# Low parts of the dense weights in place of the raw tiles, with five raw buffers

**Profile.** The page is one execution under the profiler, slowest core; times in us unless marked ns, Lnnn a source line. Parts: engine busy times, 40 slices in busy tenths (PEclk is TensorE's granted clock), DMA queues, the critical chain, the costliest instruction groups (busy, mean ns, idle before and its releaser), DMA issues.

```text
span 1392.6 us, 18177 instructions
## 1 busy us (share of the span) xinstructions
PE 1338.2 (96%) x7137; PEld 721.4 (52%) x7137; DVE 536.2 (39%) x979; ACT 382.0 (27%) x573; POOL 64.1 (5%) x124
## 2 busy tenths in 40 slices
PE   9999999979999999999999999999999999999997
PEld 9899988768898633333333333333333333333332
DVE  5778889866554412222212222221121221212212
ACT  5676677474354401001100100110001100001001
POOL 2000000000600000000000000000000000000000
PEclk9999999999999999999999999999999999999999
DMA  6533555544955999999999999999999999999995
GB/s 224 183 121 122 186 179 181 212 151 164 312 187 226 375 417 430 430 431 430 431 432 433 429 432 432 431 431 432 432 430 432 432 431 431 432 432 431 431 433 246
DMA packets 65632, 481.64 MB, mean 346 GB/s; under 512 B 4912, under 2 KB 5072, under 8 KB 41008
## 3 DMA queue, kind: packets, MB, share of 16 engines
q1 hardware_dynamic: 63456, 473.74, 83.1%
q0 software_dynamic: 2128, 7.24, 1.6%
HBM read 479.88 MB, written 1.08 MB: 345 GB/s over the span
## 4 chain that ended last, share of the span: by engine, by line
PE 53%; DMA 27%; DVE 4%; ACT 2%; issue 1%; DVEq 0%; SPq 0%; ACTq 0%
DMA ring<-in_w_dn 23%; PE bank L888 20%; PE bank L529 10%; PE bank L898 10%; PE bank L967 4%; PE bank L911 3%; DVE w_lo L1453 2%; PE bank L947 1%; PE bank L929 1%; ACT w_hi L1063 1%; DMA raw<-in_w_ckv 1%; DMA raw<-in_w_gate 1%; PE bank L920 1%; DMA raw<-in_w_ssm_o 1%; DVE conv L1891 1%
## 5 line engine op out<-in xcount | busy, mean ns | idle before, releaser
L888 PE MATMUL bank<-ring,xe 128*64 128x512 f32 x2048 | 447.1, 594 | 1.0 <-DVE xe L1988 0.9
L888 PEld LDWEIGHTS bank<-ring,xe 128*64 128x64 f32 x2048 | 144.2, 137 | 298.1 <-issue 283.9
L898 PE MATMUL bank<-ring,ae 128*64 128x512 f32 x1008 | 225.9, 595 | 23.0 <-DMA ring<-in_w_dn 22.9
L1982 DVE TENSOR_TENSOR h<-bank,h 128x512 f32<-128x512 f32 x124 | 79.9, 686 | 252.8 <-PE bank L967 252.8
L1453 DVE TENSOR_TENSOR w_lo<-raw,w_hi 128x2048 fp32r<-128x2048 f32 (+1 forms) x66 | 152.7, 2320 | 57.7 <-ACT w_hi L1063 57.5
L529 PE MATMUL bank<-xta,w_hi 128*128 128x256 f32 x912 | 169.2, 287 | 1.3 <-DVE xta L1483 1.3
L1970 DVE TENSOR_SCALAR gg<-bank 128x512 f32<-128x512 f32 x32 | 22.1, 692 | 370.7 <-PE bank L888 370.7
L898 PEld LDWEIGHTS bank<-ring,ae 128*64 128x64 f32 x1008 | 72.1, 137 | 173.8 <-issue 139.4
L529 PEld LDWEIGHTS bank<-xta,w_hi 128*128 128x128 f32 x912 | 141.5, 190 | 5.5 <-issue 4.6
L1365 ACT ACTIVATE gg<-gg 128x512 f32<-128x512 f32 x32 | 20.2, 630 | 447.5 <-DVE gg L1970 447.5
L1063 ACT ACTIVATE w_hi<-raw 128x2048 fp32r<-128x2048 f32 (+1 forms) x66 | 124.9, 1895 | 59.7 <-DMA raw<-in_w_in 17.2
(11 more groups left out here) (316 smaller groups left out, 1276.9 us busy)
## 6 DMA issues: line engine op xcount, KB each, us to landing
ring<-in_w_gu SPq DMA_DIRECT2D x128, 2048.0 KB, 39.1
ring<-in_w_dn SPq DMA_DIRECT2D x63, 2048.0 KB, 38.6
raw<-in_w_in SPq DMA_DIRECT2D x24, 1024.0 KB, 5.1
raw<-in_w_ssm_o SPq DMA_DIRECT2D x8, 1024.0 KB, 5.0
raw<-in_w_gate SPq DMA_DIRECT2D x8, 1024.0 KB, 5.1
raw<-in_w_ckv SPq DMA_DIRECT2D x8, 1024.0 KB, 5.4
gm<-decay_rows POOLq DMA_DIRECT2D x8, 512.0 KB, 4.2
raw<-in_w_attn_o SPq DMA_DIRECT2D x4, 1024.0 KB, 6.6
```

Source lines behind the costliest of these rows:

```text
L888: res = mm(bank[b][SLOTS * n:SLOTS * n + SLOTS, :], xe[:, 2 * k + kk, :], w[:, at:at + TN], start=False, stop=k == GU_TILES - 1 and kk == ...
L898: res = mm(bank[2][SLOTS * n:SLOTS * n + SLOTS, :], ae[:, 4 * q + kk, :], ring[m % RING][:, cols], start=False, stop=q == DN_TILES - 1 and ...
L1982: res = V.tensor_tensor(h[:, c, cols], bank[6 + n][:, :], h[:, c, cols], ALU.add)
```

**Starting point.**

| | us |
|---|---|
| median of 3 runs | 1391.72 |
| lowest, highest | 1391.42, 1393.99 |
| profiled execution: time | 1394.36 |
| profiled execution: span in the trace | 1392.6 |
| TensorE busy with matmuls | 1338.2 |
| VectorE busy | 536.2 |
| ScalarE busy | 382.0 |

**Computes.**

```python
u = rmsnorm(h, norm_mix_w[l])
q, k, v, z, xbc, dt_raw = jnp.split(u @ w_in[l], IN_SPLITS, axis=-1)
attn = sliding_window_attention(q, k, v, attn_sinks[l])
ssm = mamba2_mixer(z, xbc, dt_raw, conv_w[l], conv_b[l], dt_bias[l], a_log[l], d_skip[l], ssm_norm_w[l])
gates = jax.nn.sigmoid(u @ w_gate[l] + b_gate[l]).reshape(bsz, seq, N_BRANCHES, D_MODEL)
merged = gates[..., 0, :] * (attn @ w_attn_o[l]) + gates[..., 1, :] * (ssm @ w_ssm_o[l])
h = h + merged @ w_out[l]
h = h + cross_attention(rmsnorm(h, norm_cross_w[l]), rmsnorm(mem, norm_mem_w[l]), w_cq[l], w_ckv[l], w_co[l])
h = h + moe_ffn(rmsnorm(h, norm_ffn_w[l]), w_router[l], b_router[l], w_gu[l], b_gu[l], w_dn[l], b_dn[l])
```

**Change tried.** The low part of tile t is written over its raw tile (`w_lo` i lies at the address of `raw` i), so a raw buffer is held until TensorE has read the low part, and the load waits for TensorE (`pe_tiles`) in place of VectorE (`lo_done`). The eight buffers of 8 KB become five for raw and low values and three for high parts. The first tiles (`kvdt`) are narrower and take the same packed view for the low part. Four ring buffers lie over other neighbours, and so two early ring loads move by one tile in the order of issue, and ring buffer 5 is loaded ahead of 6.

```diff
--- before.py
+++ after.py
@@ -40,7 +40,7 @@
 
 
 TK, TN = 4, 512
-RAW, HL = 2, 3
+RAW, HL = 5, 3
 RING = 10
 UNROLL = 5
 COLS = 136
@@ -163,7 +163,7 @@
 
 GU_TILES, DN_TILES = KD // 2, KD // 4
 TILES = GU_TILES + DN_TILES
-assert TD % HL == 0 and UNROLL * TILES % RING == 0 and (NE - 2) % UNROLL == 0
+assert TD % HL == 0 and TD % RAW == 1 and UNROLL * TILES % RING == 0 and (NE - 2) % UNROLL == 0
 PASSES = [-(-(NE * r - 2) // UNROLL) for r in range(1, ROUNDS + 1)]
 
 
@@ -189,11 +189,12 @@
             weights_at[name] = top[0]
             return place(name, [P, TK, TN], dt)
 
-        raw = [weights(f"raw{i}") for i in range(RAW)]
-        w_hi, w_lo = [], []
-        for i in range(HL):
-            w_hi.append(weights(f"w_hi{i}", F32R))
-            w_lo.append(weights(f"w_lo{i}", F32R))
+        held = {}
+        for name in ("raw1", "raw2", "raw3", "w_hi0", "raw4", "w_hi1", "raw0", "w_hi2"):
+            held[name] = weights(name, F32R if name[0] == "w" else F32)
+        raw = [held[f"raw{i}"] for i in range(RAW)]
+        w_hi = [held[f"w_hi{i}"] for i in range(HL)]
+        w_lo = [place(f"w_lo{i}", [P, TK, TN], F32R, at=weights_at[f"raw{i}"]) for i in range(RAW)]
         h = place("h", [P, NT, D])
         ident = place("ident", [P, P])
         upto_at = top[0]
@@ -291,7 +292,7 @@
         cpt = [put(f"cpt{i}", [P, NT, T]) for i in range(2)]
 
         ring_at = [arena + at * KB for at in (32, 48, 0, 92, 64)]
-        ring_at += [weights_at[held] for held in ("raw0", "w_hi0", "w_hi1", "w_hi2")] + [arena + 16 * KB]
+        ring_at += [weights_at[held] for held in ("raw1", "raw3", "raw4", "raw0")] + [arena + 16 * KB]
         assert len(ring_at) == RING
         ring = [place(f"ring{i}", [P, 4 * D], at=at) for i, at in enumerate(ring_at)]
         fw = place("fw", [P, D], at=ring_at[2])
@@ -410,7 +411,7 @@
                 kind, _, w, row, col, tiles = BLOCKS[n]
                 dst = raw[t % RAW]
                 if t >= RAW:
-                    sp.wait_ge(S("lo_done"), t - RAW + 1)
+                    sp.wait_ge(S("pe_tiles"), t - RAW + 1)
                 loaded = S(f"raw{t % RAW}_loaded")
                 if kind == "kvdt":
                     sp.dma_start(first_view(dst), A["w_kvdt"][i, :, :, :]).then_inc(loaded, 16)
@@ -426,10 +427,10 @@
                     sp.wait_ge(S("merged_hi"), KD // 2)
                     sp.wait_ge(S("mem_hi"), KD // 2)
                     load_gu(1, 0, 1)
-                if t == TD - 3:
+                if t == TD - 2:
                     sp.wait_ge(S("pe_tiles"), LAST_TILE["cq", 1] + 1)
                     load_gu(2, 0, 2)
-                if t == TD - 2:
+                if t == TD - 1:
                     sp.wait_ge(S("pe_tiles"), LAST_TILE["cv", 1] + 1)
                     load_gu(3, 0, 3)
 
@@ -446,10 +447,10 @@
 
             sp.wait_ge(S("cprobs_made"), CH)
             load_tile(4)
+            sp.wait_ge(S("pe_tiles"), TD - 3)
+            load_tile(5)
             sp.wait_ge(S("pe_tiles"), TD - 2)
             load_tile(6)
-            sp.wait_ge(S("lo_done"), TD)
-            load_tile(5)
             sp.wait_ge(S("pe_tiles"), TD - 1)
             load_tile(7)
             sp.wait_ge(S("pe_tiles"), TD)
@@ -831,7 +832,8 @@
                 elif kind == "co":
                     wait_moved("cross", 2 * i + 1)
                 pe.wait_ge(S("lo_done"), t + 1)
-                hi, lo = w_hi[t % HL], w_lo[t % HL]
+                hi = w_hi[t % HL]
+                lo = first_view(w_lo[t % RAW]) if kind == "kvdt" else w_lo[t % RAW]
                 first, last = i == 0, i == tiles - 1
                 if kind == "kvdt":
                     width = KVD + SH
@@ -1449,8 +1451,8 @@
                 kind = next(b[0] for b in BLOCKS if LAST_TILE[b[:2]] >= t)
                 width = 2 * KVD + SH if kind == "kvdt" else TN
                 dve.wait_ge(S("hi_done"), t + 1)
-                src = first_view(raw[t % RAW]) if kind == "kvdt" else raw[t % RAW][:, :, :]
-                V.tensor_tensor(w_lo[t % HL][:, :, 0:width], src,
+                in_place = (lambda w: first_view(w)) if kind == "kvdt" else (lambda w: w[:, :, :])
+                V.tensor_tensor(in_place(w_lo[t % RAW]), in_place(raw[t % RAW]),
                                 w_hi[t % HL][:, :, 0:width].bitcast(F32), ALU.subtract).then_inc(S("lo_done"), 1)
 
             def norm_rows(src, dst, name, cols, made, weight=None):
```

**Predicted.** The prediction took the expert stage as bound by the weight stream and the dense stage by TensorE; 2.5 + 2 + 0.5 = 5.0 us, so 1391.7 - 5.0 = 1386.7 us, range 1382 to 1391.5.

**Outcome.** Run time stayed within half a per cent, down by 0.38%.

| | us |
|---|---|
| before, 8 runs on the same chip | 1393.2 (1390.31 to 1395.9) |
| after, 8 runs | 1388.12 (1385.83 to 1388.9) |
| ratio, 95% interval | 0.9962 [0.9953, 0.9971] |
| profiled execution after: time, span | 1388.07, 1386.3 |

The kernel became 0.38% faster, about 5.3 us (0.0038 x 1393). The profiled execution after is at its kernel's median; that of before (1394.36) was about 1 us above its own, so the 6.3 us between the two spans are that much too large.

The account below looks back on a forecast made before the run.

Parts of the forecast that it names:

- The expert stage passes what the dense stage gains on to the end: Expert stage, 520 to 1340 us: bound by the weight stream at 431 GB/s, it passes dense-stage gains on almost one for one.
- Most of the waits for raw loads lie off the path, and only what they delay behind them counts: Dense stage: of the high-part copy's 17.2 and 11.7 us of load waits, only what they delay behind them counts.
- 2 us of the 3.3 us hole ahead of the score products: Start of the dense stage: TensorE's 3.3 us wait before the decay product was to shrink by 2 us.
- 2.5 us of the 6.5 us for which TensorE waits for the normed memory rows: Dense stage, gate sum at 296.74 us: earlier splits were to give back about 2.5 of TensorE's 6.5 us idle.
- 0.5 of the 2.6 us behind the convolution: Dense stage, behind the convolution: about 0.5 us of TensorE's 2.6 us wait was to be gained.
- The way to the other side, five loads in one burst at the start, 4 us lost: Start: burst delays first rows or tiles, early ring tiles collide with raw ones; 4 us lost, 1395.5 us; slower 0.07.

**Why the total was right, and which terms were wrong.**

**The main cause.** The kernel is 0.38% faster because the dense raw tiles are loaded earlier, and for nothing else in the change that the runs resolve: the changed kernel with the old wait put back (a load waits for the low part two tiles before) took 1393.5 us where the kernel before took 1393.1, a ratio of 1.0003 [0.9995, 1.0012]. By the medians the larger part is made by the first eight tiles (the two intervals overlap a little): with only those loaded ahead the ratio was 0.997 [0.9958, 0.9981], with only the others loaded ahead 0.9986 [0.9977, 0.9994].

How it works at the start is seen on VectorE (timeline: start, duration, work, idle before and what ended it). Before:

```profile
23.02 2.29 DVE L1453 TENSOR_TENSOR w_lo<-raw,w_hi 128x2048 fp32r<-128x2048 f32 x1 [3.58 <-ACT w_hi L1063]
25.23 0.48 DVE L1860 COPY vv<-bank 128x128 f32<-128x128 f32 x2
...
36.33 4.49 DVE L1453 TENSOR_TENSOR w_lo<-raw,w_hi 128x2048 fp32r<-128x2048 f32 x2
40.85 0.22 DVE L1517 COPY acum<-bank 128x64 f32<-128x64 f32 x1
```

After:

```profile
20.10 2.29 DVE L1455 TENSOR_TENSOR w_lo<-raw,w_hi 128x2048 fp32r<-128x2048 f32 x1 [0.52 <-ACT w_hi L1065]
22.31 0.48 DVE L1862 COPY vv<-bank 128x128 f32<-128x128 f32 x2
...
39.11 0.23 DVE L1519 COPY acum<-bank 128x64 f32<-128x64 f32 x1 [1.62 <-PE bank L560]
```

VectorE works in order. Before, it stood 3.58 us for the fourth tile, so all that follows it ran late. The sums that the first score product needs come behind three more splits (a split is the making of a tile's high and low part), the last two of them just ahead, and were copied only at 40.85. After, VectorE stood 0.52 us for the fourth tile, and the same copy of sums waits for TensorE (1.62 us) and not TensorE for it.

Point by point:

- *The expert stage passes what the dense stage gains on to the end.* Right: the same TensorE instruction starts 6.35 us earlier at 520 us and 6.23 earlier at 1380; DMA runs at 431 GB/s in that stage in both kernels.
- *Most of the waits for raw loads lie off the path, and only what they delay behind them counts.* Right: the waits of ScalarE's high-part copies for tiles of `w_in` and `w_gate` fell from 28.9 to 4.8 us, and 5.3 us were gained.
- *2 us of the 3.3 us hole ahead of the score products.* Right: it fell to 1.1 us, and with the old wait put back it was 3.2. But the term was priced as idle time alone. **The sum left out the clock.** Before, the granted clock was at its lower level (1.2 GHz) for 6.8 us from 40.7 us on, inside this hole (38.6 to 41.9 us); after, it stayed at 2.4 GHz there, and TensorE gained another 2.5 us. With throwaway products put into that hole of the kernel before, the clock stayed full too. Part came back: in the kernel after a 3.4 us stretch at 1.2 GHz appears 1 us behind a 2.2 us hole that ends at 231.8 us, and costs 1.5 us. Over all timed runs the mean granted clock rose from 0.9932 to 0.9953, by my estimate 5.7 us less at the lower level (2 x 0.00205 x 1390), worth some 2 of the 5.3 us at the price above (2.5 us for 6.8). The page "TensorE: Matmul & The Clock Gate" of the Trainium skill (section "What's actually happening") says that the clock follows how busy the array has recently been; this hole and its filling agree with it.
- *2.5 us of the 6.5 us for which TensorE waits for the normed memory rows.* Wrong: the hole shrank by 0.7 us, to 5.8, and even that is not shown to come from the loads, as in the kernel before with only the hole at the start filled, whose loads are as late as ever, it was 5.9. The step that failed was that earlier loads bring the gate sum, and with it the norm, 2.5 us closer to TensorE. ScalarE, a high part ahead of these sums (two tiles before the one whose split stands just ahead of the gate sum; timeline: start, duration, work, idle before and what ended it), before and after:

```profile
278.22 1.92 ACT L1063 ACTIVATE w_hi<-raw 128x2048 fp32r<-128x2048 f32 x1 [2.33 <-DMA raw<-in_w_gate]
```

```profile
272.74 1.92 ACT L1065 ACTIVATE w_hi<-raw 128x2048 fp32r<-128x2048 f32 x1 [3.65 <-PE bank L530]
```

  After, it waits for TensorE to free a high buffer, of which there are three as before, so a load that lands still earlier would not move it. (In the kernel before with its first hole filled this high part, at 276.27, waited for TensorE too.) VectorE, kernel after:

```profile
289.97 2.29 DVE L1455 TENSOR_TENSOR w_lo<-raw,w_hi 128x2048 fp32r<-128x2048 f32 x1
...
292.17 1.28 DVE L1922 TENSOR_TENSOR sig<-bank,bgate 128x512 f32<-128x512 f32 x2
...
295.91 1.22 DVE L1929 TENSOR_TENSOR att<-att,sig 128x1024 f32<-128x1024 f32 x1 [2.46 <-ACT sig L1338]
```

  The gate sum starts 2.20 us after its split (292.17 and 289.97), and before it was 2.20 us too (296.74 and 294.54). VectorE keeps a lead of 4.57 us at every instruction from 283 to 309 us: from there on the chain of gate sums, sigmoids and norms moved as one block, with its inner waits (2.46 us for the sigmoid) as they were. TensorE itself was 2.7 us ahead at 292 us, so the block came 1.9 us closer to it; 1.2 of these went with a wait of TensorE for a low part at 293 us, and 0.7 were left for the hole.
- *0.5 of the 2.6 us behind the convolution.* Wrong, it gave nothing: 2.6 us in both. VectorE is busy 9.6 (before) and 9.8 us (after) of the 10 us from 230 to 240 us, so it is VectorE's own work that TensorE waits for, not a load.
- *Left out of the sum: TensorE's own waits for low parts.* They were 0.95 us at 293 and 0.61 at 387 us in the profiled execution before and none after. The chain before ran through three loads on its way to the second. But they vary from one execution to the next: the changed kernel with the old wait put back, and the kernel before with its first hole filled, showed neither, and gained 3.2 and 3.4 us on the profiled execution before between 292 and 390 us, where the kernel after gained 3.6. So for the later part mainly the time speaks (0.9986 with the later loads ahead alone); how it comes about, by these waits, by the shorter hole or by the clock, stays open.
- *The way to the other side, five loads in one burst at the start, 4 us lost.* It did not show. In the kernel after, the high part of the first tile waits 0.9 us for its load and TensorE is 0.4 us behind at 20 us; but the changed kernel with the old wait put back, which has no burst, waits 0.6 us there and is 0.4 us behind as well. (1391.7 and 4 us lost make 1395.7 us, not 1395.5.)

The sum of 5.0 us met the measured 5.3 by luck, as its misses cancel. It had 2 us for the start, where loading only the first eight tiles ahead gave 4.2, and 3.0 us for the later loads, where loading only those ahead gave 1.9. At the start the clock was missing, +2.5 us, with -1.5 at a later hole; of the two later terms the one of 0.5 gave nothing and the one of 2.5 at most 0.7.

**What to carry to other kernels.**

Where the last engine of a chain is nearly always busy, the waits for loads that a deeper load queue removes on the engines in front of it are not worth their length (here 51.8 us of them in all became 9.6, for 5.3 gained). Look at which later work those engines do late, because they run in order and stood for a load, and price only that. Where a shorter hole of TensorE is expected, look at the granted clock behind it: here it was worth as much as the hole (2.5 us beside 2.1), and part of it came back at another hole (1.5 us). Before a stage's term is put into the sum, find the start of the chain that ends in its hole: once the loads are early, it may start at a buffer that the waiting engine itself has to free, as here the high part at 272.7 us, and then the whole chain moves with that engine. And before a difference between two traces is put down to a change, look at a second execution under the old rule: here 3.2 of the 3.6 us from 292 us on were there without the change.

**What the runs showed of the hardware.**

One low part took 5.6 us where the median is 2.3, beside work of GpSimd. Timeline of the kernel before, 366 to 379 us:

```profile
370.22 5.42 POOL L2151 TENSOR_TENSOR bst<-bst,btab 32x1536 f32<-32x1536 f32 x1
375.71 3.42 POOL L2153 CAST btab<-bst 32x1536 fp32r<-32x1536 f32 x1
```

and the line of the subtraction in the chain of waits of the same stretch (start, duration, work):

```profile
372.21 5.59 DVE w_lo L1453
```

VectorE's subtraction starts at 372.21 and ends at 377.80, behind that of GpSimd, which starts at 370.22 and ends at 375.64; its last 2.2 us are the length that it has elsewhere. The Trainium skill, page "SBUF — State Buffer", section "SBUF: two separate sides", says that a VectorE operation with two inputs in SBUF and a GpSimd operation that reads SBUF share a pair of ports, that the first to start holds it for its whole length and that the other waits; these numbers agree. In the changed kernel the subtraction at 364.67 (2.29 us) had started 0.2 us ahead of GpSimd's, and it was GpSimd's that took 5.47 us, where the same operation at 357.81 took 3.50. No run isolates what this is worth.

The clock: a 2.2 us hole of TensorE, which ends between 231.8 and 236.8 us, was followed about 1 us later by 3.4 us at the lower level in the three profiled kernels whose clock had stayed full at 40 us, and by none in the three where it had fallen there. They also reach the hole at different times: it ends at 236.05 us in the kernel before, with no fall, at 235.33 us with the first hole filled, where the clock fell at 236.59, and at 231.79 in the kernel after, where it fell at 232.84. What decides it was not tested; the gain of a hole closed is thus not safe to add to that of the next.
